# A latent attention layer whose latents lose their norm factor: the factor goes into v's copy and the query exponent per token, the rotation angles are made later, and k starts on other banks

### Which function is being tuned?

```python
def rmsnorm_2(x, g):
    xf = x.astype(F32)
    y = xf * lax.rsqrt(jnp.mean(xf * xf, axis=-1, keepdims=True) + NORM_EPS)
    return (y * g.astype(F32)).astype(x.dtype)

def mla_mixer(hn, positions, w_down, q_norm, kv_norm, w_uq, w_ukv, w_o):
    b, s, _ = hn.shape
    c = hn @ w_down
    cq, ckv, kr = jnp.split(c, [MLA_Q_RANK, MLA_Q_RANK + MLA_KV_RANK], axis=-1)     # 384, 256, 32
    q = (rmsnorm_2(cq, q_norm) @ w_uq).reshape(b, s, MLA_HEADS, MLA_NOPE + MLA_ROPE)  # 16 heads, 64 + 32
    kv = (rmsnorm_2(ckv, kv_norm) @ w_ukv).reshape(b, s, MLA_HEADS, MLA_NOPE + MLA_V)
    q_nope, q_rope = jnp.split(q, [MLA_NOPE], axis=-1)
    k_nope, v = jnp.split(kv, [MLA_NOPE], axis=-1)
    q = jnp.concatenate([q_nope, apply_rope(q_rope, positions)], axis=-1)
    k_rope = jnp.broadcast_to(apply_rope(kr[:, :, None, :], positions), (b, s, MLA_HEADS, MLA_ROPE))
    k = jnp.concatenate([k_nope, k_rope], axis=-1)
    o = causal_softmax_attention(q, k, v, 1.0 / math.sqrt(MLA_NOPE + MLA_ROPE))
    return o.reshape(b, s, MLA_HEADS * MLA_V) @ w_o
```

### Which lines change?

In `ffn(2)` the rotation angles (VectorE) and their sine (ScalarE) are moved from before the first eight chunk splits of the down projection to behind them.

In the latent attention no latent is scaled any more. The query latent is rounded and rested straight from PSUM with its gain alone (`rest_query`), v is made from the same unscaled latent as k, and the copies `ml_c` and the functions `scale_latent`, `round_latent` and `rest_latent` are gone. `token_sums` makes, with eight matmuls of one output column, the key factor and the query's sum of squares as one number per token on partitions (bank 4); `latent_roots` and `query_root` turn the latter into an inverse root, in `ml_tok`. v's copy multiplies by the key factor. For q the row maximum is multiplied by the token's factor (one small VectorE operation per head pair in `biased_max`), and the exponent takes the factor as its scale. Waits of TensorE follow: the first q pair waits for the last k to be read, no longer for v's copy, and k and v go round the banks in another order.

```diff
--- before
+++ after
@@ -87,7 +87,7 @@
...
 FILL = (3, 9)
 GATE_BANK = (4, 6, 7, 5)
-K_BANK, V_BANK, O_BANK = (0, 1, 2, 3, 7, 0, 1, 2), (3, 7, 0, 1), (0, 1, 6, 7)
+K_BANK, V_BANK, O_BANK = (3, 7, 0, 1, 2, 3, 7, 0), (1, 2, 3, 7), (0, 1, 6, 7)
 UNITS = ((0, 1), (1, 2), (2, 4), (4, 6), (6, 8))
 BESIDE = 8
...
@@ -181,7 +181,7 @@
...
                 ml_k = sb("ml_k", [P, KD, T], where=f)
                 ml_v = sb("ml_v", [P, 2, D], where=f)
-                ml_c = sb("ml_c", [P, 5, T], where=f)
+                ml_tok = sb("ml_tok", [P, 5 * T], where=f)
                 ml_pr = [sb(f"ml_pr{i}", [P, 2, 384], where=f) for i in range(3)]
                 ml_rs = [sb(f"ml_rs{i}", [P, T], where=f)[:] for i in range(2)]
...
@@ -609,12 +608,12 @@
...
                 round_hid(PAIRS - 1, (PAIRS - 1) % 2)
                 d0 = C0[f"dn{f}"]
+                with act.Fori(0, 2) as it:
+                    for s in range(RING):
+                        split_hi(Chunk(d0 + s, it).ahead())
                 if f == 2:
                     act.wait_ge(cs_arg, 1)
                     nc.scalar.activation(ml_cs[:], ml_ang, ACT.Sin).then_inc(cs_made, 1)
-                with act.Fori(0, 2) as it:
-                    for s in range(RING):
-                        split_hi(Chunk(d0 + s, it).ahead())
                 if f >= 2:
                     act.wait_ge(p_landed, 16 * (f - 1))
...
@@ -628,8 +627,8 @@
...
                     for t, (lo, hi) in enumerate(((0, P), (P, 384))):
                         n = 4 * m + 2 * i + t
-                        last = nc.scalar.activation(pr[:, i, lo:hi], pr[:, i, lo:hi], ACT.Exp, scale=-1.0,
-                                                    bias=st[:, 0, n:n + 1], accum_out=st[:, 1, n:n + 1])
+                        last = nc.scalar.activation(pr[:, i, lo:hi], pr[:, i, lo:hi], ACT.Exp,
+                                                    scale=ml_tok[:, t:t + 1] if a else -1.0, bias=st[:, 0, n:n + 1], accum_out=st[:, 1, n:n + 1])
                 last.then_inc(exp_made, 1)
 
...
@@ -996,24 +995,26 @@
...
                 b, n = ((2, 2), (4, 1), (0, 2))[s]
                 two = ps[:, s, 0:n * T].rearrange("p (b t) -> p b t", b=n)
-                nc.scalar.activation(ml_c[:, b:b + n, :], two, ACT.Copy)
                 nc.scalar.activation(xt[:, b:b + n, :], two, ACT.Square).then_inc(c_evac, 1)
+                for k, h in ((((2, 0),), (), ((0, 0), (1, 1)))[s]):
+                    nc.scalar.activation(xA[:, k, 0, :], half(s, h), ACT.Copy, scale=col("q_norm", k)).then_inc(lq_hi, 1)
                 if s < 2:
                     nc.scalar.activation(xA[:, 3 + s, 0, :], half(s, 1 - s), ACT.Copy,
                                          scale=col("c_norm", s)).then_inc(kv_hi, 1)
 
-            def latent_root(j, nth):
-                act.wait_ge(c_ss, nth)
-                inverse_root(ml_rs[j], half(4 + j, 0), (384, 256)[j], c_rs)
-
-            def round_latent(k, nth):
-                act.wait_ge(c_made, nth)
-                nc.scalar.activation(xA[:, k if k < 3 else k + 2, 0, :], xt[:, k, :], ACT.Copy).then_inc(c_hi, 1)
+            def latent_roots():
+
+                act.wait_ge(c_ss, 2)
+                own.mark(nc.scalar.activation(ml_tok[:, 0:2], ps[:, 4, 0:2], ACT.Ln, bias=col("eps"), scale=1.0 / 384))
+                own.mark(nc.scalar.activation(ml_tok[:, 2:4], ps[:, 4, 2:4], ACT.Copy))
+                own.wait()
+                nc.scalar.activation(ml_tok[:, 0:2], ml_tok[:, 0:2], ACT.Exp, scale=-0.5).then_inc(c_rs, 1)
 
             def v_copy(i):
                 wait_up(act, 8 + i)
                 t, n = divmod(i, 2)
-                nc.scalar.activation(ml_v[:, t, 512 * n:512 * n + 512], ps[:, V_BANK[i], :], ACT.Copy).then_inc(ml_evac, 1)
+                nc.scalar.activation(ml_v[:, t, 512 * n:512 * n + 512], ps[:, V_BANK[i], :], ACT.Copy,
+                                     scale=ml_tok[:, 2 + t:3 + t]).then_inc(ml_evac, 1)
 
             def q_copy(m):
...
@@ -1026,19 +1027,16 @@
...
             latent(1)
             split_nope_hi(Chunk(c0 + 1).ahead())
-            latent_root(1, 1)
+            act.wait_ge(c_ss, 1)
+            inverse_root(ml_rs[1], half(5, 0), 256, c_rs)
             split_hi(Chunk(c0 + 2).ahead())
             latent(2)
-            round_latent(3, 1)
-            round_latent(4, 2)
-            latent_root(0, 2)
             split_hi(Chunk(c0 + 3).ahead())
+            latent_roots()
             act.wait_ge(fold_done, 1)
             nc.scalar.activation(ml_rope_k[:], half(6, 0), ACT.Copy).then_inc(kr_copied, 1)
             v_copy(0)
             v_copy(1)
-            for k in range(3):
-                round_latent(k, 3 + k)
             split_hi(Chunk(c0 + 4).ahead())
             v_copy(2)
...
@@ -1256,11 +1254,11 @@
...
                 rest_hid(PAIRS - 1, (PAIRS - 1) % 2)
                 d0 = C0[f"dn{f}"]
-                if f == 2:
-                    rope_angles()
                 with dve.Fori(0, 2) as it:
                     for s in range(RING):
                         split_lo(Chunk(d0 + s, it).ahead())
+                if f == 2:
+                    rope_angles()
                 if f >= 2:
                     dve.wait_ge(p_hi, f - 1)
...
@@ -1284,7 +1282,7 @@
...
 
 
-            def biased_max(a, m, bias, sign):
+            def biased_max(a, m, bias, sign, by=None):
 
                 dve.wait_ge(scored, KD * a + m + 1)
...
@@ -1295,6 +1293,12 @@
...
                         last = nc.vector.tensor_tensor_reduce(pr[:, i, lo:hi], ps[:, 4 + i, lo:hi], bias(i, t), sign, 3e38,
                                                               ALU.add, ALU.min, st[:, 0, n:n + 1])
+                if by is not None:
+                    link(last)
+                    mx = st[:, 0, 4 * m:4 * m + 4].rearrange("p (i t) -> p i t", t=2)
+                    last = nc.vector.scalar_tensor_tensor(out=mx, in0=mx, scalar=-1.0,
+                                                          in1=by.unsqueeze(1).broadcast_to([P, 2, 2]), op0=ALU.mult,
+                                                          op1=ALU.mult)
                 last.then_inc(max_made, 1)
 
...
@@ -1725,19 +1729,22 @@
...
                                         ALU.subtract).then_inc(lo_made, 1)
 
-            def scale_latent(j, nth):
-
-                dve.wait_ge(c_rs, nth)
-                refine(ml_rs[j], half(4 + j, 0), (384, 256)[j], ml_pr[1][:, 0, 0:T])
-                for k in ((0, 1, 2), (3, 4))[j]:
-                    gain = col("q_norm", k) if j == 0 else col("c_norm", k - 3)
-                    nc.vector.scalar_tensor_tensor(out=xt[:, k, :], in0=ml_c[:, k, :], scalar=gain, in1=ml_rs[j],
-                                                   op0=ALU.mult, op1=ALU.mult).then_inc(c_made, 1)
-
-            def rest_latent(k, nth):
-                dve.wait_ge(c_hi, nth)
-                x = xA[:, k if k < 3 else k + 2]
-                nc.vector.tensor_tensor(x[:, 1, :], xt[:, k, :], x[:, 0, :].bitcast(F32), ALU.subtract).then_inc(c_lo, 1)
+            def rest_query(nth, k, s, h):
+
+                dve.wait_ge(lq_hi, nth)
+                nc.vector.scalar_tensor_tensor(out=xA[:, k, 1, :], in0=half(s, h), scalar=col("q_norm", k),
+                                               in1=xA[:, k, 0, :].bitcast(F32), op0=ALU.mult,
+                                               op1=ALU.subtract).then_inc(lq_lo, 1)
+
+            def query_root():
+
+                dve.wait_ge(c_rs, 2)
+                y, tmp = ml_tok[:, 0:2], ml_tok[:, 4:6]
+                link(nc.vector.tensor_tensor(tmp, y, y, ALU.mult))
+                link(nc.vector.scalar_tensor_tensor(out=tmp, in0=ps[:, 4, 0:2], scalar=EPS * 384, in1=tmp, op0=ALU.add,
+                                                    op1=ALU.mult))
+                link(nc.vector.tensor_scalar(tmp, tmp, 0.5 / 384, -1.5, ALU.mult, ALU.add))
+                link(nc.vector.tensor_tensor(y, y, tmp, ALU.mult))
 
             def k_scale(m):
...
@@ -1753,7 +1760,7 @@
...
 
             def ml_max(m):
-                biased_max(1, m, lambda i, t: ml_bias[:, P:T] if t == 0 else ml_bias[:, 0:T], 1.0)
+                biased_max(1, m, lambda i, t: ml_bias[:, P:T] if t == 0 else ml_bias[:, 0:T], 1.0, ml_tok[:, 0:2])
 
             split_nope_lo(Chunk(c0).ahead())
...
@@ -1765,22 +1772,20 @@
...
             dve.wait_ge(cs_made, 1)
             nc.vector.tensor_tensor(ml_kr[64:128, :], half(1, 1)[64:128], ml_cs[64:128, :], ALU.mult).then_inc(kr_made, 1)
+            rest_query(1, 2, 0, 0)
             split_nope_lo(Chunk(c0 + 1).ahead())
             scale_early(N_ML, 2, c0 + 2, 2)
-            scale_latent(1, 1)
-            k_scale(0)
-            k_scale(1)
-            rest_latent(3, 1)
-            rest_latent(4, 2)
-            k_scale(2)
-            k_scale(3)
+            dve.wait_ge(c_rs, 1)
+            refine(ml_rs[1], half(5, 0), 256, ml_pr[1][:, 0, 0:T])
+            rest_query(3, 0, 2, 0)
```

(52 more changed lines are left out.)

### Where does the old version spend its time?

How to read it: one execution, slowest core, us unless ns; L and a number is a source line. 1 busy time by engine, 2 the same in 40 slices (tenths; PEclk the granted TensorE clock), 3 DMA queues, 4 the chain that set the end, 5 groups by cost and what they waited for, 6 DMA issues and landing times.

```text
span 1333.2 us, 29291 instructions
## 1 busy us (share of the span) xinstructions
PE 1302.9 (98%) x12212; PEld 1270.5 (95%) x12212; DVE 913.4 (69%) x1294; ACT 756.1 (57%) x979; POOL 44.1 (3%) x37
## 2 busy tenths in 40 slices
PE   8999999999999999999999999999999999999997
PEld 8999999998999999999989899999999889999997
DVE  4779776488479776478654277666478879666456
ACT  6657664367667664367554165555366777554444
POOL 1010000010010000010000010000001001000000
PEclk9999999999999999999999989999999999999999
DMA  8455555555345555535312036553634335555520
GB/s 330 172 208 190 190 189 190 189 190 202 116 159 196 188 187 203 185 136 188 133 34 96 5 103 230 184 188 133 253 120 173 127 130 209 200 189 189 189 96 32
DMA packets 31980, 220.61 MB, mean 165 GB/s; under 512 B 3712, under 2 KB 3840, under 8 KB 6160
## 3 DMA queue, kind: packets, MB, share of 16 engines
q1 hardware_dynamic: 30672, 213.36, 44.7%
q0 software_dynamic: 784, 4.85, 1.1%
q10 hardware_dynamic: 432, 1.05, 0.2%
HBM read 218.20 MB, written 1.05 MB: 164 GB/s over the span
## 4 chain that ended last, share of the span: by engine, by line
PE 84%; DVE 9%; ACT 4%; issue 1%; DMA 1%; POOL 0%; SPq 0%; DVEq 0%; ACTq 0%; POOLq 0%
PE ps L1838 21%; PE ps L1839 20%; PE ps L1840 20%; PE ps L1849 17%; DVE w_lo L1100 3%; PE ps L1844 2%; PE ps L1845 1%; PE ps L1846 1%; ACT w_hi L504 1%; DVE xt L1152 1%; PE ps L2060 1%; DMA raw<-stream 1%; DVE xA L1162 0%; DVE xB L1162 0%; DVE xB L1124 0%
## 5 line engine op out<-in xcount | busy, mean ns | idle before, releaser
L1100 DVE TENSOR_TENSOR w_lo<-raw,w_hi 128x2048 fp32r<-128x2048 f32 x197 | 449.6, 2287 | 147.8 <-ACT w_hi L504 147.4
L504 ACT ACTIVATE w_hi<-raw 128x2048 fp32r<-128x2048 f32 x197 | 375.9, 1913 | 172.9 <-PE ps L1840 167.6
L1838 PE MATMUL ps<-xB,w_hi 128*128 128x256 f32 x1120 | 316.4, 282 | 6.5 <-DVE xB L1662 3.4
L1839 PE MATMUL ps<-xB,w_hi 128*128 128x256 f32 x1120 | 314.0, 280 | 0.0
L1840 PE MATMUL ps<-xB,w_lo 128*128 128x256 f32 x1120 | 314.0, 280 | 0.0
L1838 PEld LDWEIGHTS ps<-xB,w_hi 128*128 128x128 f32 x1120 | 212.1, 189 | 8.1 <-DVE xB L1662 3.6
L1839 PEld LDWEIGHTS ps<-xB,w_hi 128*128 128x128 f32 x1120 | 212.1, 189 | 0.5 <-issue 0.4
L1838 PE MATMUL ps<-xA,w_hi 128*128 128x256 f32 x744 | 211.0, 284 | 1.6 <-ACT ml_v L1016 1.1
L1840 PEld LDWEIGHTS ps<-xB,w_lo 128*128 128x128 f32 x1120 | 211.9, 189 | 0.0
L1840 PE MATMUL ps<-xA,w_lo 128*128 128x256 f32 x744 | 207.8, 279 | 0.0
L1839 PE MATMUL ps<-xA,w_hi 128*128 128x256 f32 x744 | 207.7, 279 | 0.0
(11 more groups left out here) (285 smaller groups left out, 1861.1 us busy)
## 6 DMA issues: line engine op xcount, KB each, us to landing
raw<-stream SPq DMA_DIRECT2D x199, 1024.0 KB, 4.8
raw<-stream SPq DMA_DIRECT2D x4, 512.0 KB, 8.6
at_bias<-rel POOLq DMA_DIRECT2D x1, 2048.0 KB, 8.2
hT<-x_t SPq DMA_DIRECT2D x4, 256.0 KB, 7.7
lora_w<-lora POOLq DMA_DIRECT2D x1, 1024.0 KB, 5.1
out_t<-xt SPq DMA_DIRECT2D x4, 256.0 KB, 2.4
hcon<-hyc POOLq DMA_DIRECT2D x1, 576.0 KB, 4.0
wsT<-wst ACTq DMA_DIRECT2D x1, 512.0 KB, 4.3
```

The costliest lines, as they stand in the source:

```text
L504: nc.scalar.activation(w_hi[c.slot][:], raw[c.slot][:], ACT.Copy).then_inc(hi_made, 1)
L1100: nc.vector.tensor_tensor(w_lo[c.slot][:], raw[c.slot][:], w_hi[c.slot][:].bitcast(F32), ALU.subtract).then_inc(lo_made, 1)
L1838: nc.tensor.matmul(out, wh, xh, start=start, stop=False, skip_group_check=True)
L1839: nc.tensor.matmul(out, wh, xl, start=False, stop=False, skip_group_check=True)
```

### What were the times without the change?

| | |
|---|---|
| time, median of 3 runs | 1334.51 us (1334.04 to 1335.72) |
| the profiled execution's own time | 1334.98 us |
| its span in the profile | 1333.2 us |
| granted TensorE clock | 0.995 of full speed |
| TensorE matmul (PE) busy | 1302.9 us, 98% |
| TensorE weight load (PEld) busy | 1270.5 us, 95% |
| VectorE (DVE) busy | 913.4 us, 69% |
| ScalarE (ACT) busy | 756.1 us, 57% |
| DMA queue of the weights | 213.36 MB, 44.7% of 16 engines |
| chain that ended last | PE 84%, DVE 9%, ACT 4%, issue 1%, DMA 1% |

### What was expected?

TensorE was taken to bound the kernel nearly everywhere. Terms of -1.8, -1.1, -0.1 and +0.35 gave -2.7 us, about -3.0 with restarts: 1331.5 us, between 1329.8 and 1333.4.

### Did it help?

The kernel needs nearly the same time, 0.33% less.

| | before | after |
|---|---|---|
| time, median of 10 runs each | 1334.03 us (1332.87 to 1336.27) | 1330.09 us (1327.72 to 1332.58) |
| ratio | | 0.9967, 95% interval 0.9956 to 0.9977 |
| span of the profiled execution | 1333.2 us | 1325.9 us |
| its granted clock | 0.995 | 0.997 |

A forecast was written before the change was run, and what follows sets the result against it.

The forecast's parts named there:

- the gain at the fold: Latent attention: the 0.5 us wait before the fold goes, but the fifth k block waits some 0.4 us; about 0.1 left.
- TensorE bounds what follows, so a gain made here stays: Nearly everywhere: TensorE is busy 98% of the span, and nothing behind a gain is bound by another engine.
- All of the 1.8 us in the down projection goes: Third feed-forward layer, down projection: with splits before the angles, TensorE's 1.8 us wait goes; three ready chunks prevent a new one.
- The first q pair loses its 1.1 us wait: Latent attention: TensorE waits for k's last copy, which ends long before, instead of v's copy; 1.1 us gone.
- Sixteen one-column matmuls cost 0.35 us more than six wide ones: Token sums: six matmul instructions in 1.46 us become sixteen of one column in 1.8 us, 0.35 us more.
- The linked VectorE operation in each head pair lies off the path: Softmax maximum in the head pairs: the extra VectorE operation lies off TensorE's path and is put at nothing.
- Sum: Whole kernel: -1.8 - 1.1 - 0.1 + 0.35 = -2.7 us; with restart costs behind three waits, about -3.0 us.
- ScalarE and VectorE lose about 2 and 4 us of work: Latent attention: ScalarE loses about 2 us and VectorE about 4 us of work, beside TensorE's path.

### Why was the prediction right in direction and too small?

The prediction was 1331.5 us, 3.0 us below the 1334.5 then known; the kernel takes 1330.09 us, inside the forecast range of 1329.8 to 1333.4, and the gain by the ratio is 4.4 us (3.1 to 5.9). The step that failed is the one that kept only 0.1 us of the gain at the fold, by a new wait of 0.4 us for the rests made from bank 2: that wait did not come, and the gain there was 0.58 us. The main cause of the gain is that two waits of TensorE, which is busy for 98% of the span, are gone. What each is worth was read from the traces as the time from the end of one weight chunk to that of a later one, a stretch. The wait in the down projection for the first weight split behind the rotation angles (1.8 us by the waits) is gone and its stretch is 2.04 us shorter; with the angles moved alone this stretch shortened by the same 2.04 us. The wait of the first q pair for v's copy (1.1 us) is gone and its stretch is 1.37 us shorter; with the latent part alone it was the same 1.37 us. Between the two traces the stretches that the change touches sum to -3.4 us.

Step by step:

- *TensorE bounds what follows, so a gain made here stays.* Right: from the end of the first q chunk to the end of the last weight chunk the kernels took 275.27 us before and 275.36 after.
- *All of the 1.8 us in the down projection goes, and the angles behind eight splits cause no new wait.* Right, at 2.04 us with the restart. TensorE waits for nothing between 915 and 950 us in after. The cause is shown by the order of waits in the kernel before: VectorE stood 4.0 us for the positions, ScalarE then 7.3 us for the angles, and only then was the next chunk split, the one that TensorE ran dry for.
- *The first q pair loses its 1.1 us wait.* Right, at 1.37 us with the restart. The reason given, the new banks, is half of it: with v's outputs put back into the banks that q needs, and the rest of the change kept, the wait was 0.4 us and the stretch 0.64 us longer than after, so 0.73 us comes with the rest of the latent part. ScalarE's list explains it: the three roundings of the query latent, which held its split and v's third copy up by 0.92 us, are gone, and its copies with the factor are about 0.09 us longer. The prediction had put the lighter work of ScalarE and VectorE wholly beside the path.
- *The fifth k block waits 0.4 us for the rests of bank 2, so that 0.1 us is left of the 0.5 us at the fold.* This step failed, and on TensorE's side. The rests were forecast for 1.0 us behind the root's refinement and ended 0.92 us behind it, at 1021.07 us in after. But TensorE began the fifth block at 1021.31 us, 0.24 us behind their end and not 0.4 us ahead of it: it takes 2.14 us from the start of the fold to the fifth block. The kernel before shows the same 2.14 us (1025.61 to 1027.75), so with the fold 0.58 us earlier TensorE comes at 1027.17 there, behind the forecast end of the rests at 1027.0; the prediction had it at about 1026.6. Which part of the way it took as too short, it does not say. So the whole gain from the fold's vanished wait stands up to the fourth k block: the first k chunk is 0.58 us earlier, where 0.1 us had been counted.
- *Sixteen one-column matmuls cost 0.35 us more than six wide ones.* A little small: the second k chunk gives back 0.49 us. The forecast set 1.8 us beside the 1.46 us in which the six were under way, but such a time includes the end of the last matmul, which overlaps the next one: from their start to the next matmul the six took 1.10 us and the sixteen 1.70 us, and the next matmuls got going 0.11 us sooner. TensorE is held by the sixteen for 0.11 us each, where the three matmuls of a k block, with 256 output columns, start every 0.12 us: one output column does not make such a matmul cheap. The Trainium skill, in "TensorE: Matmul & The Clock Gate", section "LDWEIGHTS (loading the stationary operand)", says that a weight load's time goes by its columns, in ns their number over 1.2; an estimate from it is 107 ns for 128 columns and 1.7 us for sixteen loads. The trace agrees in the pace, 0.11 us from one to the next.
- *The linked VectorE operation in each head pair lies off the path.* Right: without it the eight pairs and all behind them, to the last weight chunk, took 275.33 us in place of 275.36.
- *Sum.* Forecast -1.8 - 1.1 - 0.1 + 0.35 and 0.3 for restarts, about -3.0 us. Measured -2.04 - 1.37 - 0.58 + 0.49, and 0.1 more on what follows, -3.4 us. The term that was mis-sized is the third, by the 0.4 us wait that did not come (0.58 in place of 0.1); the two removed waits with their restarts gave 3.41 in place of 3.2, and the token sums took back 0.14 more than forecast.
- *ScalarE and VectorE lose about 2 and 4 us of work.* By the busy times of the whole kernel VectorE lost 2.0 us and ScalarE none (756.1 us before, 756.8 after).

What the stretches do not hold is the last 0.5 to 1 us to the timed 3.9 to 4.4 us. It is not explained for certain, and no larger than the spread of the times. The granted clock of 86 timed runs lies between 0.992 and 0.998, and a linear fit of time to it (0.8 us for 0.001) with one level per kernel, done on 44 runs of before and 9 to 12 of each other kernel, puts after at 4.0 +- 0.7 us below before, the moved angles alone at 2.7 +- 0.7, the latent part alone at 1.6 +- 0.7, and after with v's banks put back at 3.3 +- 0.8 us (95%). All four hold the values from the stretches (3.4, 2.0, 1.4, and 2.8, which is 3.4 less the 0.64 that the banks give). The raw ratio of the moved angles alone, 0.9972, is 3.7 us (2.4 to 4.9) and does not: its runs had a mean clock of 0.9963 beside 0.9954 of before, worth 0.7 us by the fit. Whether removing the wait also makes half-clock stretches rarer there is left open, since none was caught in the down projection in any of the three traces that have the wait.

The large difference of the profiled spans, 7.2 us, must not be read as the gain. 3.8 us of it lie in the first 775 us, where the code is the same: the start of the weights, and one 3.4 us stretch at half clock near 67 us, worth 1.55 us, which three of the traces of changed kernels lack and three have.

### What carries over to other kernels?

In a kernel bound by one engine, find that engine's few waits, ask at each what ended last and what that stood behind in its own queue, and sum them: two waits of 1.8 and 1.1 us were worth 3.4 us here, while the work dropped from the other engines gave some 0.7 us of it. A preparation that needs a late DMA should not stand at the head of an in-order queue that also feeds the bounding engine. When buffers go round, give the first new outputs the banks that nobody still has to read: with k's old banks the same change had a 1.9 us wait. Compare two traces chunk by chunk before believing the difference of their spans.

### What did the runs show of the hardware that was not expected?

A wait of 1.9 us was followed by a clock at half: with k's old banks the matmuls behind the wait started every 0.21 us in place of 0.12 from 1029 us on, for 3.4 us, and the wait cost 3.5 us in all. The same did not happen behind the wait of 1.6 to 1.8 us in the down projection in the three traces that have it. Two other waits, in code that all eight traced kernels share, show how it varies: TensorE stands 2.0 to 2.1 us near 64 us in all of them, and in five the clock fell to half within 1.5 us of its end; it stands 1.8 to 1.9 us near 805 us, and in four of the eight the clock fell within 1 us of its end. The Trainium skill, in "TensorE: Matmul & The Clock Gate", "What's actually happening", names the two clock levels, 1.2 and 2.4 GHz, and says the window by which activity is judged runs freely and does not start with the kernel; the traces agree in that the half-clock stretch near 67 us comes in some executions of the same code and not in others. A single trace therefore cannot show that a wait is cheap, and a wait that is removed may be worth more in the mean of many executions than in one trace; the runs here do not settle by how much.
